# Attention output transposed by VectorE in 32x32 blocks and stored in four column stores a block; one load of three patterns in mixing

## The chip, the cores and the metric

The kernel runs on one core of one Trainium2 chip. The metric is the device time of one execution in microseconds (us), the median over runs. TensorE does matmuls and transposes, ScalarE and VectorE elementwise work and reductions, GpSimd some of both; SyncE issues most DMAs, from a queue that it works off in program order.

## The reference

A small encoder of one layer is run on a sequence of 2048 tokens and on one of 1024, all in float32, with a model width of 1024. A token's projection is split: 512 columns each of queries, keys and values for dilated attention (8 heads of 64), the rest for a gated unit and for attention over a memory. Dilated attention is what the change concerns:

```python
DILATED_PATTERNS = ((128, 1), (512, 4), (2048, 16))
for window, dil in DILATED_PATTERNS:
    radius = window // (2 * dil)          # 64 in all three
    o, lse = banded_attention(by_residue(q), by_residue(k), by_residue(v), radius)
w = jax.nn.softmax(jnp.stack(lses), axis=0)
o_a = jnp.einsum('pbsh,pbshd->bshd', w, jnp.stack(outs))
```

For dilation d the tokens are split by their residue modulo d, and within a residue each query attends to the keys at most 64 places away. The three outputs of a token are then mixed, with weights from the log-sum-exp of each. After that come a norm, the output product, a residual, and a layer of 16 experts where each expert chooses its tokens.

## The kernel before, in words

`build` (L2542) runs five phases one after the other, with a barrier of all engines between them: `memory_phase`, `project_phase`, `attend_phase`, `mix_phase`, `expert_phase`. The projection leaves queries and keys in DRAM already transposed (`qT`, `kT`: head dimension on the partitions, tokens along the row), values as `v`, token by token. Its own transposes by VectorE in 32x32 blocks are `turn32` (L576 to 578), stored by `store_turned` (L391 to 396).

`attend_phase` (L1050) works through 72 blocks of 128 queries, all eight heads of one block together (`attention_blocks`, L830). Their order: 16 blocks of dilation 1, 16 of dilation 4 and 16 of dilation 16 for the long sequence, then 8, 8 and 8 for the short one. A block of dilation 1 or 4 sees two chunks of 128 keys, one of dilation 16 sees one. In the short sequence a dilation-16 block holds two residues of 64 queries each (`per` is 2). A block is worked in two halves (`NU` = 144 units) of four heads, each head pair being numbered by `jj`.

Each engine has its program written out by hand, and they meet through semaphores:
- GpSimd gathers a block's queries out of the transposed ones, `first.gathered(c)` (L1180), three blocks ahead at most; each block's queries lie in the order that `Block128.queries` (L775) gives them, by residue modulo 16.
- TensorE, for unit n: `turn(n, jj)` transposes the probabilities (L1230), `scores(n + 2)` makes the scores two units ahead (L1220), `values(n, jj)` (L1243) multiplies by the values. The product comes out transposed: head dimension on the partitions, queries along the row of `ps_o`. In every second unit `back(c)` (L1251) transposes the block before back, four times 128x128, from the copy `oT` into the same `ps_o`.
- ScalarE, for unit n: copies transposed probabilities (`out_p`, L1291), in every second unit copies `ps_o` to `oT` (`out_oT`, L1285), and takes exponentials of units n+1 and n+2 (L1278).
- VectorE, for unit n: copies transposed probabilities (`out_p`, L1336), in every second unit (n odd, block n//2 - 1) copies the output to `o` (`out_o`, L1340), and masks the scores of unit n+2 (L1327; the memset L1323 stands before it). The mask of a block's first half waits until the store of the block four before has landed (L1321), since `o` has four buffers. The masks' minimum and the exponentials' sum go into 16 more columns of `o`, behind its 512.
- SyncE, for block c: `store(c)` (L1124) when `out_o(c)` is done, then `load_v(c + 4)` (L1120), the values of four blocks on. `Block128.outputs` (L818) gives a block's stores: one in dilation 1, four in dilation 4, one or two in dilation 16. `Block128.values` (L798) gives its loads: two, eight, and one or two. In the first blocks it also loads transposed queries and keys in pieces, and after block 9 the output weights, 4 MB (L1147).

Three DRAM tensors `o0`, `o1`, `o2` (3072 rows of 528) hold the three patterns' outputs token by token. `mix_phase` (L1367) goes through 24 tiles of 128 tokens: `Early.load_o` (L944) loads a tile from each of the three and one of `obc`; `Join` makes the weights (`shift`, `weigh`, `divide`, L989 to 1012), scales each pattern by its own (`scale`, L1014 to 1019), adds them and norms the result; TensorE transposes it and multiplies by `w_out` in three passes. The first two tiles' joining is done inside the attention phase already.

The rows of `masks` and the arrays handed to the kernel are made in `constants` (L2600) and `lay_out` (L2625), in NumPy.

Of the kernel before, what the change touches and what calls it, by code (L numbers as in the profile page):

```python
# [30 lines left out]
P = 128  # L31
# [290 lines left out]
def project_phase(nc, A, kmT, vm, w_hi, w_lo, tok, first):  # L322

    with Phase(nc, "prj") as ph:
# [55 lines left out]
        with nc.Block() as block:  # L380
# [169 lines left out]
            def _(dve):  # L550
# [120 lines left out]
                nc.vector.tensor_copy(*first.gathered(0)).then_inc(first.first_q, 1)  # L671
# [90 lines left out]
class Block128:  # L762
# [12 lines left out]
    def queries(self, qT):  # L775

        base = self.seq * SEQS[0]
        v = qT[:, :, base:base + SEQS[self.seq]].rearrange("p j (n d) -> p j d n", d=16)
        if self.dil == 1:
            return v[:, :, :, 8 * self.at:8 * self.at + 8]  # L780
        if self.dil == 4:
            v = v.rearrange("p j (m s) n -> p j s m n", s=4)[:, :, self.residue, :, :]
            return v[:, :, :, 32 * self.at:32 * self.at + 32]
        return v[:, :, self.residue:self.residue + self.per, :]
# [33 lines left out]
    def outputs(self, dram, o):  # L818

        base = self.seq * SEQS[0]  # L820
        rows = dram[base:base + SEQS[self.seq], :].rearrange("(n d) c -> n d c", d=16)
        if self.dil == 1:
            return [(rows[8 * self.at:8 * self.at + 8, :, :].rearrange("n r e -> r n e"), o)]
        if self.dil == 4:
# [33 lines left out]
class First:  # L858
# [63 lines left out]
    def gathered(self, c):  # L922

        b = self.blocks[c]
        shape = {1: dict(r=16), 4: dict(r=4), 16: dict(r=b.per)}[b.dil]
        return self.q[:, c % self.RQ, :, :].rearrange("p j (r n) -> p j r n", **shape), b.queries(self.qT)


class Early:
# [13 lines left out]

    def load_o(self, sp, A, t, u):  # L944
# [8 lines left out]
class Join:  # L953


    def __init__(self, nc, early, left):
# [13 lines left out]
        self.stat = own("stat", [P, 160])  # L970
        self.half = own("half", [P, 1])
# [17 lines left out]
    def shift(self, dve, t, u, n):  # L989

        nc, s, o3 = self.nc, self.s, self.early.o3
        dve.wait_ge(self.early.o_loaded[u], 64 * n)
# [10 lines left out]
    def divide(self, dve, t, u):  # L1003
# [8 lines left out]
        nc.vector.tensor_tensor(self.heads(self.wfin), self.heads(self.wts), self.over(self.rtot), ALU.mult).then_inc(s["wfin_sb"], 1)  # L1012

    def scale(self, dve, t, u, j):  # L1014
        if j == 0:
            dve.wait_ge(self.s["wfin_sb"], t + 1)
        v = self.early.o3[:, u, j, 0:D_A].rearrange("p (h c) -> p h c", h=HA)
        by = self.wfin[:, j * HA:(j + 1) * HA].rearrange("p (h one) -> p h one", one=1).broadcast_to([P, HA, HD])
# [31 lines left out]
def attend_phase(nc, A, w, early, join, first):  # L1050
# [15 lines left out]
    with Phase(nc, "att") as ph:  # L1066
# [12 lines left out]
        oT = ph.sb("oT", [P, 2, 4, P])  # L1079
# [13 lines left out]
        oT_sb, back_ps = ph.sem("oT_sb"), ph.sem("back_ps")  # L1093

        v_count, o_count = [], []
        for c, b in enumerate(blocks):
            n = 16 * len(b.values(A["v"], v[:, 0, :, :]))
            v_count.append(n + (v_count[c - RV] if c >= RV else 0))
            n = 16 * len(b.outputs(A[f"o{b.which}"], o[:, 0, :]))
# [10 lines left out]
        with nc.Block() as block:  # L1110
            @block.sync
            def _(sp):
# [11 lines left out]
                def store(c):  # L1124
                    sp.wait_ge(o_sb, c + 1)
                    for dst, src in blocks[c].outputs(A[f"o{blocks[c].which}"], o[:, c % RO, :]):
                        sp.dma_start(dst, src).then_inc(o_stored[c % RO], 16)
# [31 lines left out]
            def _(pool):  # L1159
# [12 lines left out]
                for c in range(1, NB):  # L1172
# [7 lines left out]
                    nc.gpsimd.tensor_copy(*gathered(c)).then_inc(q_set, 1)  # L1180
# [18 lines left out]
            def _(pe):  # L1199
# [58 lines left out]
                for n in range(NU):  # L1258
                    turn(n, 0)
                    turn(n, 1)  # L1260
                    if n % 2 and n > 1:
                        back(n // 2 - 1)
# [4 lines left out]
                back(NB - 1)  # L1267

            @block.scalar
            def _(act):  # L1270
# [25 lines left out]
                for n in range(NU):  # L1296
                    out_p(n)
                    if n % 2 == 0 and n:
                        out_oT(n // 2 - 1)
# [11 lines left out]
                out_oT(NB - 1)  # L1311

            @block.vector
            def _(dve):
# [434 lines left out]
def expert_phase(nc, A, affinity, slots, table, stored):  # L1749
# [18 lines left out]
    with Phase(nc, "exp") as ph:  # L1768
# [131 lines left out]
        with nc.Block() as block:  # L1900
# [507 lines left out]
            def _(pe):  # L2408
# [129 lines left out]
SCRATCH = dict(qT=(P, HA // 2, TOK), kT=(P, HA // 2, TOK), v=(KV_ROWS, D_A), obc=(TOK, D_B + D_C), o0=(TOK, O_COLS), o1=(TOK, O_COLS),  # L2538
               o2=(TOK, O_COLS), xn=(TOK, XN_COLS), y=(TOK, D))
# [60 lines left out]
def constants():  # L2600
# [12 lines left out]
    for which, d in enumerate((16, 4)):  # L2613
        n = P // d
        t = q % n * d + q // n
# [4 lines left out]
    masks[:, 6, :P] = np.where(np.abs(w[:, :P] - q) <= 64, 0, NEG)  # L2620
# [4 lines left out]
def lay_out(i):  # L2625
# [3 lines left out]
    a = {k: np.asarray(v) for k, v in i.items()}  # L2629
    return dict(  # L2630
        x=np.concatenate([a["x_prompt"][0], a["x_sample"][0]]), mem=np.concatenate([a["mem_prompt"][0], a["mem_sample"][0]]),
        w_in=a["w_in"][0], w_mem_kv=a["w_mem_kv"][0], w_out=a["w_out"][0], w_router=a["w_router"][0],
        w_gate=a["w_gate"][0], w_up=a["w_up"][0], w_down=a["w_down"][0],
        g_mix=cols(a["g_mix"]), g_mem=cols(a["g_mem"]), g_out=cols(a["g_out"]),
# [20 lines left out]
```

## Time and profile before

| | us |
|---|---|
| median of 3 runs | 3275.35 |
| lowest, highest | 3273.14, 3279.58 |
| the profiled execution, its own time | 3277.48 |
| its span | 3275.7 |
| TensorE busy in the span | 3155.2 (96%) |
| VectorE, ScalarE, GpSimd busy | 1692.1, 1401.0, 733.4 |

The profile is of one execution. Its time is that of the device, the span is from the first to the last instruction seen. The program moves 476.13 MB by DMA. The attention phase lies between about 800 and 1244 us of the span, mixing from 1246 to about 1595, the experts from there to the end. A row of the timeline tells start and length in us, engine, line of the kernel, operation, and what it writes and reads. `SPq` is an issue by SyncE's queue; its length is the time that the queue was held, not that of the transfer.

### The profile page before, as it was taken

What the parts mean: (1) busy time and instruction counts of PE and PEld (TensorE: products, weight loads), DVE (VectorE), ACT (ScalarE), POOL (GpSimd) and SP (SyncE); (2) the same over time, 40 slices, a digit from 0 to 9 for tenths busy, and PEclk for the clock granted to TensorE, in tenths of its full rate; (3) what the DMA queues carried; (4) which work ended last, traced back from release to release, by engine and by line L of the source; (5) the groups of instructions that cost most, each with busy time, mean ns of one, the idle gap of its engine ahead of it and who ended that gap; (6) DMA issues with size and microseconds to landing.
All of it is one profiled execution on the core that took longest, in us unless ns stands there. A gap on an engine that the chain in (4) does not pass through costs nothing. (4 is left out here: it accounts for less than half of the span.)

```text
span 3275.7 us, 52173 instructions
## 1 busy us (share of the span) xinstructions
PE 3155.2 (96%) x19180; PEld 2749.7 (84%) x19180; DVE 1692.1 (52%) x3635; ACT 1401.0 (43%) x2948; POOL 733.4 (22%) x752
## 2 busy tenths in 40 slices
PE   7999999997999998999589999999999999999997
PEld 5888888886777777888489999999999999999996
DVE  5455545544677774555554444444444344443555
ACT  4333333333788883333333333333333333333443
POOL 0111111113312451222123102222112222112332
PEclk9999999999999999999689999999999999999998
DMA  6221222224744545555347666777666777666895
GB/s 214 61 54 47 59 58 53 51 60 145 244 118 117 161 109 161 196 190 183 111 138 175 152 146 168 169 169 168 135 157 166 163 169 160 142 162 166 229 280 210
DMA packets 389120, 476.13 MB, mean 145 GB/s; under 512 B 131904, under 2 KB 268864, under 8 KB 388800
## 3 DMA queue, kind: packets, MB, share of 16 engines
q1 hardware_dynamic: 368192, 404.35, 46.3%
q0 software_dynamic: 20736, 69.22, 8.5%
q8 instruction: 120, 1.97, 0.3%
q14 instruction: 72, 0.59, 0.1%
HBM read 361.44 MB, written 112.00 MB: 145 GB/s over the span
## 5 line engine op out<-in xcount | busy, mean ns | idle before, releaser
L2183 DVE TENSOR_TENSOR exp_lo<-exp_stage,exp_hi 128x2048 fp32r<-128x2048 f32 x192 | 440.1, 2293 | 563.6 <-ACT exp_hi L1746 563.6
L1746 ACT ACTIVATE exp_hi<-exp_stage 128x2048 fp32r<-128x2048 f32 x192 | 366.4, 1909 | 9.3 <-PE exp_ps_t L2484 4.3
L2460 PE MATMUL exp_ps_g<-exp_xT_hi,exp_lo 128*128 128x384 f32 x1024 | 343.6, 336 | 7.5 <-DVE exp_lo L2183 6.4
L2460 PE MATMUL exp_ps_g<-exp_xT_hi,exp_hi 128*128 128x384 f32 x1024 | 343.0, 335 | 0.0
L2460 PE MATMUL exp_ps_g<-exp_xT_lo,exp_hi 128*128 128x384 f32 x1024 | 342.9, 335 | 0.0
L2460 PE MATMUL exp_ps_u<-exp_xT_hi,exp_lo 128*128 128x384 f32 x1024 | 342.3, 334 | 0.0
L2460 PE MATMUL exp_ps_u<-exp_xT_hi,exp_hi 128*128 128x384 f32 x1024 | 342.0, 334 | 0.0
L2460 PE MATMUL exp_ps_u<-exp_xT_lo,exp_hi 128*128 128x384 f32 x1024 | 342.0, 334 | 0.0
L1990 POOL DMA_INDIRECT scratch_y<-exp_area,route_slots x45 | 93.0, 2066 | 936.1 <-issue 900.5
L1278 ACT ACTIVATE att_prob<-att_prob,att_o 128x256 f32<-128x256 f32 (+1 forms) x576 | 265.9, 464 | 78.6 <-DVE att_o L1327 75.4
L1942 POOL DMA_INDIRECT exp_xe<-scratch_xn,exp_rows_of x180 | 214.5, 1191 | 103.8 <-issue 54.6
L2089 ACT ACTIVATE exp_hT_hi<-exp_hid 128x768 fp32r<-128x768 f32 x64 | 54.2, 847 | 409.2 <-DVE exp_hid L2222 409.2
L1327 DVE CUSTOM_DVE_ANT_0 att_prob<-att_ps_s,first_masks 128x256 f32<-128x256 f32 (+1 forms) x576 | 183.7, 375 | 34.9 <-issue 34.8
L2460 PEld LDWEIGHTS exp_ps_g<-exp_xT_hi,exp_lo 128*128 128x128 f32 x1024 | 192.9, 188 | 8.9 <-DVE exp_lo L2183 6.7
L2460 PEld LDWEIGHTS exp_ps_g<-exp_xT_lo,exp_hi 128*128 128x128 f32 x1024 | 192.9, 188 | 0.6
L2460 PEld LDWEIGHTS exp_ps_g<-exp_xT_hi,exp_hi 128*128 128x128 f32 x1024 | 192.8, 188 | 0.0
L2460 PEld LDWEIGHTS exp_ps_u<-exp_xT_hi,exp_lo 128*128 128x128 f32 x1024 | 192.2, 188 | 0.2
L2460 PEld LDWEIGHTS exp_ps_u<-exp_xT_lo,exp_hi 128*128 128x128 f32 x1024 | 192.2, 188 | 0.0
L2460 PEld LDWEIGHTS exp_ps_u<-exp_xT_hi,exp_hi 128*128 128x128 f32 x1024 | 192.2, 188 | 0.0
L2080 ACT ACTIVATE exp_act_g<-exp_ps_g 128x768 f32<-128x768 f32 x64 | 52.0, 813 | 283.6 <-PE exp_ps_g L2460 283.6
L2222 DVE TENSOR_TENSOR exp_hid<-exp_act_g,exp_ps_u 128x768 f32<-128x768 f32 x64 | 61.1, 954 | 199.1 <-PE exp_ps_u L2460 199.1
L1632 PE MATMUL mix_ps_y<-out_w_hi,mix_cT_lo 128*128 128x512 f32 x384 | 156.9, 409 | 2.4 <-DVE mix_cT_lo L1546 2.4
(344 smaller groups left out, 7218.2 us busy)
## 6 DMA issues: line engine op xcount, KB each, us to landing
exp_stage<-in_w_gate SPq DMA_DIRECT2D x256, 256.0 KB, 5.3
exp_stage<-in_w_up SPq DMA_DIRECT2D x256, 256.0 KB, 5.4
exp_stage<-in_w_down SPq DMA_DIRECT2D x256, 256.0 KB, 4.0
out_qT<-scratch_o SPq DMA_DIRECT2D x72, 264.0 KB, 3.1
first_v<-scratch_v SPq DMA_DIRECT2D x64, 256.0 KB, 4.0
scratch_xn<-mix_xn SPq DMA_DIRECT2D x24, 544.0 KB, 3.0
memory_x<-in_x SPq DMA_DIRECT2D x24, 512.0 KB, 3.4
first_v<-scratch_v SPq DMA_DIRECT2D x192, 64.0 KB, 2.2
```

Of the source, the lines that this page charges most:

```text
L1278: x_ = nc.scalar.activation(p, p, ACT.Exp, bias=o[:, c % RO, h:h + 1], scale=-1.0, accum_out=o[:, c % RO, HA + h:HA + h + 1])
L1327: x_ = nc.vector.tensor_tensor_reduce(out=prob[:, n % RP, jj, f, 0:b.W], in0=ps_s[:, n % 2, f, jj, 0:b.W], in1=masks[:, b.mask, 0:b.W], sc ...
L1632: x_ = nc.tensor.matmul(ps_y[:, j, :], a[:, u, k, :], b[:, k, j * 512:(j + 1) * 512], start=(n == 0), stop=(n == 3 * KC - 1))
L1746: self.nc.scalar.activation(self.hi[:, m % self.RW, :, :], self.stage[:, m % self.RS, :, :], ACT.Copy).then_inc(self.hi_sb, 1)
L1942: nc.gpsimd.indirect_dma_start(xe[:, e % 2, j, a * Q_COLS:(a + 1) * Q_COLS], None, quarters, bass.IndirectOffsetOnAxis(ap=rows_of[:, a, at ...
L1990: nc.gpsimd.indirect_dma_start(A["y"], bass.IndirectOffsetOnAxis(ap=slots[:, j, e:e + 1], axis=0), ye[:, j, :], None, compute_op=ALU.add). ...
L2080: nc.scalar.activation(act_g[:], ps_g[:, :, 0:S], ACT.Silu).then_inc(s["act_sb"], 1)
L2089: nc.scalar.activation(hT_hi[:, 2 * j:2 * j + 2, :], hid[:], ACT.Copy).then_inc(s["h_hi_sb"], 1)
L2183: nc.vector.tensor_tensor(w_lo[:, m % RW, :, :], stage[:, m % RS, :, :], w_hi[:, m % RW, :, :].bitcast(F32), ALU.subtract).then_inc(s["w_l ...
L2222: nc.vector.tensor_tensor(hid[:], act_g[:], ps_u[:, :, 0:S], ALU.mult).then_inc(s["hid_sb"], 1)
L2460: x_ = nc.tensor.matmul(ps[:, f, 0:S], a[:, m % RW, k, f * P:(f + 1) * P], b[:, k, :], start=(n == 0), stop=(n == 3 * KC - 1))
```

## The change

Queries of a block are gathered in another order: place 32 b + t of a block holds query 4 t + b, b being 0 to 3 (with two residues to a block: 32 b + t of a residue's 64 places holds query 2 t + b). Masks are made for that order. VectorE transposes `ps_o` straight into `o`, in 32x32 blocks, with the blocks' order changed on the way. TensorE's `back` and ScalarE's `out_oT`, with their tile and their semaphores, are gone. After the transpose, partition 32 a + t of `o` holds, for each b, 128 of the 512 output columns of query 4 t + b: those of quad a. The 16 columns beside them lie as the queries do.

A block's output is stored by five transfers: for each b one of 128 partitions x 128 columns, whose DRAM side is written as quad, query, column (4 x 32 x 128), and one of the 16 columns (b, t, column: 4 x 32 x 16). With two residues to a block there are four of the first kind and two of the second (2 x 32 x 16). The three DRAM tensors become one, `o`, of 3072 x 3 x 528, and mixing loads a tile's three patterns by one transfer of 6336 bytes a row. The columns of the output stand in another order (quads of 32 within each 128 first), so the rows of `w_out` and of `g_out` are permuted in the same way in `lay_out`, and each 32 columns get their head's weight from a wider tile, made by two instructions where there was one.

```diff
     def queries(self, qT):
         base = self.seq * SEQS[0]
-        v = qT[:, :, base:base + SEQS[self.seq]].rearrange("p j (n d) -> p j d n", d=16)
+        v = qT[:, :, base:base + SEQS[self.seq]]
         if self.dil == 1:
-            return v[:, :, :, 8 * self.at:8 * self.at + 8]
...
+            v = v[:, :, P * self.at:P * self.at + P]
+        elif self.dil == 4:
+            v = v.rearrange("p j (m s) -> p j s m", s=4)[:, :, self.residue, P * self.at:P * self.at + P]
+        elif self.per == 1:
+            v = v.rearrange("p j (m s) -> p j s m", s=16)[:, :, self.residue, :]
+        else:
+            return [v[:, j].rearrange("p (t b r) -> p r b t", b=QUADS // 2, r=16)[:, self.residue:self.residue + self.per, :, :] for j in range(4)]
+        return [v.rearrange("p j (t b) -> p j b t", b=QUADS)]
...
     def outputs(self, dram, o):
         base = self.seq * SEQS[0]
-        rows = dram[base:base + SEQS[self.seq], :].rearrange("(n d) c -> n d c", d=16)
+        rows = dram[base:base + SEQS[self.seq], self.which, :]
         if self.dil == 1:
-            return [(rows[8 * self.at:8 * self.at + 8, :, :].rearrange("n r e -> r n e"), o)]
-        if self.dil == 4:
-            return [(rows[32 * self.at:32 * self.at + 32, 4 * m + self.residue, :], o[32 * m:32 * m + 32, :]) for m in range(4)]
-        part = P // self.per
-        return [(rows[0:part, self.residue + r, :], o[r * part:(r + 1) * part, :]) for r in range(self.per)]
+            mine = [rows[P * self.at:P * self.at + P, :]]
+        elif self.dil == 4:
+            mine = [rows.rearrange("(m s) c -> s m c", s=4)[self.residue, P * self.at:P * self.at + P, :]]
+        else:
+            by_residue = rows.rearrange("(m s) c -> s m c", s=16)
+            mine = [by_residue[self.residue + r] for r in range(self.per)]
+        n = QUADS // self.per
+        pairs = []
+        for r, part in enumerate(mine):
+            lanes = slice(r * n * QR, (r + 1) * n * QR)
+            turned = part.rearrange("(t b) c -> b t c", b=n)
+            for b in range(n):
+                at = (r * n + b) * P
+                pairs.append((turned[b, :, 0:D_A].rearrange("t (a c) -> a t c", a=QUADS), o[:, at:at + P]))
+            pairs.append((turned[:, :, D_A:], o[lanes, D_A:]))
+        return pairs
...
     def load_o(self, sp, A, t, u):
-        for j in range(3):
-            sp.dma_start(self.o3[:, u, j, :], A[f"o{j}"][bass.ds(t * P, P), :]).then_inc(self.o_loaded[u], 16)
+        sp.dma_start(self.o3[:, u, :, :], A["o"][bass.ds(t * P, P), :, :]).then_inc(self.o_loaded[u], 16)
         sp.dma_start(self.obc[:, u, :], A["obc"][bass.ds(t * P, P), :]).then_inc(self.o_loaded[u], 16)
...
-                def back(c):
-                    pe.wait_ge(oT_sb, c + 1)
-                    for j in range(4):
-                        x_ = nc.tensor.transpose(ps_o[:, c % 2, j * P:(j + 1) * P], oT[:, c % 2, j, :], ident[:])
-                    x_.then_inc(back_ps, 1)
...
-                def out_oT(c):
-                    act.wait_ge(pv_ps, 4 * (c + 1))
-                    ge(act, back_ps, c - 1)
-                    nc.scalar.activation(oT[:, c % 2, :, :].rearrange("p j q -> p (j q)"), ps_o[:, c % 2, :], ACT.Copy).then_inc(oT_sb, 1)
...
                 def out_o(c):
-                    dve.wait_ge(back_ps, c + 1)
-                    nc.vector.tensor_copy(o[:, c % RO, 0:D_A], ps_o[:, c % 2, :]).then_inc(o_sb, 1)
+                    dve.wait_ge(pv_ps, 4 * (c + 1))
+                    nc.vector.transpose(o[:, c % RO, 0:D_A], ps_o[:, c % 2, :].rearrange("p (j b i) -> p b j i", j=4, b=QUADS)).then_inc(o_sb, 1)
...
-SCRATCH = dict(..., o0=(TOK, O_COLS), o1=(TOK, O_COLS), o2=(TOK, O_COLS), ...)
+SCRATCH = dict(..., o=(TOK, 3, O_COLS), ...)
```

## Rows read from the trace of the kernel before

**Rows 1.** The page, its first part: busy time of each engine over the span
```profile
PE 3155.2 (96%) x19180; PEld 2749.7 (84%) x19180; DVE 1692.1 (52%) x3635; ACT 1401.0 (43%) x2948; POOL 733.4 (22%) x752
```
**Rows 2.** Busy time by stretch: blocks 0-12, 16-30, 31-46, and mixing
```profile
core 0: us, PE busy (x) PEld busy (x) DVE busy (x) ACT busy (x) POOL busy (x), PEclk, DMA share, GB/s
815.85:900.40 84.55, 80.91 (x824) 63.25 (x822) 58.69 (x254) 66.47 (x228) 29.00 (x18) 1.00 0.78 246
928.29:1021.20 92.91, 92.91 (x956) 73.16 (x956) 68.09 (x296) 77.98 (x268) 15.02 (x14) 1.00 0.49 116
1021.20:1094.24 73.04, 69.92 (x714) 50.76 (x714) 54.20 (x338) 66.86 (x303) 17.14 (x16) 1.00 0.42 126
...
1260.00:1530.00 270.00, 270.00 (x1570) 217.39 (x1570) 149.70 (x378) 102.74 (x211) 71.36 (x78) 1.00 0.55 191
```
**Rows 3.** The timeline of TensorE over two half blocks: start us, us, line
```profile
905.53 1.09 PE L1243 MATMUL att_ps_o<-att_probT,first_v 128*64 128x128 f32 x16
...
907.48 0.60 PE L1251 MATMUL att_ps_o<-first_ident,att_oT 128*128 128x128 f32 x4
...
909.08 1.09 PE L1243 MATMUL att_ps_o<-att_probT,first_v 128*64 128x128 f32 x16
...
912.19 1.09 PE L1243 MATMUL att_ps_o<-att_probT,first_v 128*64 128x128 f32 x16
```
**Rows 4.** VectorE timeline: output copies of blocks 16, 29, 32, 45, 70
```profile
928.29 0.68 DVE L1340 COPY att_o<-att_ps_o 128x512 f32<-128x512 f32 x1
...
1014.96 0.68 DVE L1340 COPY att_o<-att_ps_o 128x512 f32<-128x512 f32 x1
...
1030.27 0.69 DVE L1340 COPY att_o<-att_ps_o 128x512 f32<-128x512 f32 x1
...
1089.62 0.69 DVE L1340 COPY att_o<-att_ps_o 128x512 f32<-128x512 f32 x1
...
1240.68 0.69 DVE L1340 COPY att_o<-att_ps_o 128x512 f32<-128x512 f32 x1
```
**Rows 5.** The timeline of ScalarE in a dilation-16 block
```profile
1050.79 0.58 ACT L1285 ACTIVATE att_oT<-att_ps_o 128x512 f32<-128x512 f32 x1
1051.26 0.40 ACT L1278 ACTIVATE att_prob<-att_prob,att_o 128x128 f32<-128x128 f32 x1
```
**Rows 6.** The timeline of SyncE: issues, merged where they follow on each other
```profile
816.56 0.60 SPq L1127 DMA_DIRECT2D scratch_o<-att_o  x1
...
929.00 1.73 SPq L1127 DMA_DIRECT2D scratch_o<-att_o  x4
930.77 3.69 SPq L907 DMA_DIRECT2D first_v<-scratch_v  x8
...
964.10 5.09 SPq L907 DMA_DIRECT2D first_v<-scratch_v  x8
...
1231.67 12.79 SPq L1127 DMA_DIRECT2D scratch_o<-att_o  x8
```
**Rows 7.** Two lines of the projection: duration ns min/median/max
```profile
L578 DVE STREAM_TRANSPOSE prj_qkv<-prj_qkv x48: 699/709/715, 80.6 to 784.8; 128x512 f32<-128x512 f32 x48
...
L395 SPq DMA_DIRECT2D scratch_kT<-prj_qkv x96: 596/603/2489, 96.2 to 792.1; - x96
```
**Rows 8.** The DMA view of 10 us with two stores and two loads whole
```profile
DMA packets 577, 1.08 MB, mean 108 GB/s; under 512 B 64, under 2 KB 64, under 8 KB 576
...
q1 hardware_dynamic: 576, 1.07, 33.5%
```
**Rows 9.** The DMA view of 1 us in the projection, packets of 128 B
```profile
DMA packets 647, 0.08 MB, mean 79 GB/s; under 512 B 647, under 2 KB 647, under 8 KB 647
...
q1 hardware_dynamic: 647, 0.08, 46.2%
```
**Rows 10.** DMA issues: KB each, median us from issue to landing
```profile
scratch_kT<-prj_qkv SPq DMA_DIRECT2D x96, 64.0 KB, 2.1
```
**Rows 11.** The waits, 815 to 900 us: us in total, times, longest
```profile
DVE att_spare L1323 <- DMA scratch_o<-att_o: 7.8, 3, 3.5
```

More of the change, by code:

```diff
@@ L670, in _ @@
                 dve.wait_ge(first.q_loaded[0], 16)
-                nc.vector.tensor_copy(*first.gathered(0)).then_inc(first.first_q, 1)
+                nc.vector.tensor_copy(*first.gathered(0)[0]).then_inc(first.first_q, 1)
             @block.tensor
@@ L777, in queries, with places @@
         base = self.seq * SEQS[0]
-        v = qT[:, :, base:base + SEQS[self.seq]].rearrange("p j (n d) -> p j d n", d=16)
+        v = qT[:, :, base:base + SEQS[self.seq]]
         if self.dil == 1:
-            return v[:, :, :, 8 * self.at:8 * self.at + 8]
-        if self.dil == 4:
-            v = v.rearrange("p j (m s) n -> p j s m n", s=4)[:, :, self.residue, :, :]
-            return v[:, :, :, 32 * self.at:32 * self.at + 32]
-        return v[:, :, self.residue:self.residue + self.per, :]
+            v = v[:, :, P * self.at:P * self.at + P]
[6 more added lines that the diff above has]
+        return [v.rearrange("p j (t b) -> p j b t", b=QUADS)]
+    def places(self, q):
+        if self.per == 1:
+            return [q.rearrange("p j (b t) -> p j b t", b=QUADS)]
+        return [q[:, j].rearrange("p (r b t) -> p r b t", b=QUADS // 2, r=self.per) for j in range(4)]
     def keys(self, kP, f, j):
@@ L924, in gathered @@
         b = self.blocks[c]
-        shape = {1: dict(r=16), 4: dict(r=4), 16: dict(r=b.per)}[b.dil]
-        return self.q[:, c % self.RQ, :, :].rearrange("p j (r n) -> p j r n", **shape), b.queries(self.qT)
+        return list(zip(b.places(self.q[:, c % self.RQ, :, :]), b.queries(self.qT)))
 class Early:
@@ L970, in __init__ @@
         self.stat = own("stat", [P, 160])
+        self.wide = own("wide", [P, 3, QUADS, 4])
         self.half = own("half", [P, 1])
@@ L1011, in divide @@
         dve.wait_ge(s["rtot_sb"], t + 1)
-        nc.vector.tensor_tensor(self.heads(self.wfin), self.heads(self.wts), self.over(self.rtot), ALU.mult).then_inc(s["wfin_sb"], 1)
+        for k in range(2):
+            x_ = nc.vector.tensor_tensor(self.wide[:].rearrange("p n (f k) j -> p n f k j", k=2)[:, :, :, k, :],
+                                         self.wts.rearrange("p (n j f) -> p n f j", n=3, f=2),
+                                         self.rtot.rearrange("p (one j f) -> p one f j", one=1, f=2).broadcast_to([P, 3, 2, 4]), ALU.mult)
+        x_.then_inc(s["wfin_sb"], 1)
     def scale(self, dve, t, u, j):
@@ L1016, in scale @@
             dve.wait_ge(self.s["wfin_sb"], t + 1)
-        v = self.early.o3[:, u, j, 0:D_A].rearrange("p (h c) -> p h c", h=HA)
-        by = self.wfin[:, j * HA:(j + 1) * HA].rearrange("p (h one) -> p h one", one=1).broadcast_to([P, HA, HD])
+        v = self.early.o3[:, u, j, 0:D_A].rearrange("p (h c) -> p h c", c=QR)
+        by = self.wide[:, j, :, :].rearrange("p a (j one) -> p (a j) one", one=1).broadcast_to([P, 4 * QUADS, QR])
         self.nc.vector.tensor_tensor(v, v, by, ALU.mult).then_inc(self.s["scaled3"], 1)
@@ L1098, in attend_phase @@
             v_count.append(n + (v_count[c - RV] if c >= RV else 0))
-            n = 16 * len(b.outputs(A[f"o{b.which}"], o[:, 0, :]))
+            n = 16 * len(b.outputs(A["o"], o[:, 0, :]))
             o_count.append(n + (o_count[c - RO] if c >= RO else 0))
@@ L1125, in store @@
                     sp.wait_ge(o_sb, c + 1)
-                    for dst, src in blocks[c].outputs(A[f"o{blocks[c].which}"], o[:, c % RO, :]):
+                    for dst, src in blocks[c].outputs(A["o"], o[:, c % RO, :]):
                         sp.dma_start(dst, src).then_inc(o_stored[c % RO], 16)
@@ L1179, in _ @@
                     ge(pool, scored, 2 * (c - RQ + 1))
-                    nc.gpsimd.tensor_copy(*gathered(c)).then_inc(q_set, 1)
+                    for to, v_ in gathered(c):
+                        x_ = nc.gpsimd.tensor_copy(to, v_)
+                    x_.then_inc(q_set, 1)
                     n = c - SPLIT_AT
@@ L1260, in _ @@
                     turn(n, 1)
-                    if n % 2 and n > 1:
-                        back(n // 2 - 1)
                     if n + AHEAD < NU:
@@ L1266, in _ @@
                     values(n, 1)
-                back(NB - 1)
             @block.scalar
@@ L1297, in _ @@
                     out_p(n)
-                    if n % 2 == 0 and n:
-                        out_oT(n // 2 - 1)
                     if n + 1 < NU:
@@ L2619, in constants @@
             masks[:, 3 * which + edge] = np.where(kept, 0, NEG)
-    masks[:, 6, :P] = np.where(np.abs(w[:, :P] - q) <= 64, 0, NEG)
+    masks[:, 6, :P] = np.where(np.abs(w[:, :P] - t) <= 64, 0, NEG)
     masks[:, 7, :P] = np.where(w[:, :P] // 64 == q // 64, 0, NEG)
```

19 lines of the change are left out of this document (8 added, 11 removed).

## The prediction, written before the changed kernel was run

> **What bounds the kernel now.** The page comes first: TensorE is busy for 96% of the span [rows 1], so only a stage where it can be shortened, or where it pauses, can give time back. The change touches the attention phase (about 816 to 1244 us) and the mixing phase behind it. The windows by stage say which engine to watch [rows 2]. In the dilation-4 blocks (928 to 1021 us) TensorE is busy for all of 92.91 us at full clock, ScalarE for 77.98, VectorE for 68.09. In the dilation-16 blocks it has pauses (69.92 of 73.04) and ScalarE is at 66.86. In mixing it is busy for all of 270 us, so mixing costs nothing unless its loads come late. The DMA share is 0.78 in the first dilation-1 blocks and about 0.5 later.
>
> Next the timeline, for the length of a half block [rows 3]. From one group of probability-times-value matmuls to the next is 3.55 us where the transposes back (L1251) stand between, and 3.11 us where they don't: a block is 6.67 us, and the transposes are 0.44 of it. VectorE's output copies, which come once a block, confirm it [rows 4]: 13 blocks of dilation 4 take 86.67 us, 6.67 each; 13 blocks of dilation 16 take 59.35, 4.57 each. These 4.57 us are a loop through three engines (VectorE masks, ScalarE takes the exponentials, TensorE turns them, VectorE copies them and then the output), and ScalarE's copy out_oT lies inside it with 0.47 us, start to start [rows 5].
>
> Last the queue of SyncE, since each store is issued there [rows 6]. In dilation 1 one store takes 0.60 us, in dilation 4 four take 1.73; the eight loads of values behind them take 3.69 us at best and 5.09 at worst (15 rounds, mean 4.14). So a dilation-4 block already holds the queue for 5.9 of 6.67 us.
>
> **The change, part by part.**
> TensorE's four transposes back go: 0.44 us a block in the 48 blocks of dilation 1 and 4. ScalarE's out_oT goes: 0.47 us of the loop in the 24 blocks of dilation 16 (the 0.60 of the transposes go there too, but TensorE isn't the bound). Together up to 21 + 11 = 32 us, if nothing else becomes the bound.
> VectorE's copy of 0.68 us becomes a transpose by 32x32 blocks of as many elements. The kernel has one in the projection, 0.709 us [rows 7], from SBUF; nothing shows one from PSUM with the blocks taken out of order. Bounds are 0.68 and twice 0.709; I take 0.71, the row of the same size. That is 0.03 x 24 = under 1 us in the loop.
> GpSimd's gather of queries keeps its size and gets other strides; it waits for scores with over 70 us of idle in 93 us [rows 2], so even doubled it is hidden, and the four pieces in eight blocks as well. In mixing, three loads become one of the same bytes (two issues fewer), and one more VectorE instruction of 24 elements is behind a busy TensorE. Weights, gains and masks are permuted on the host side of the layout. All nothing.
> The issues: a store becomes four transfers of 64 KB (128 runs of 512 B) and one of 8 KB (128 runs of 64 B); in the last eight blocks six in all. That is 368 issues for 152. What one costs isn't shown for this shape. Bounds are 0.43 us (the 66 KB stores of dilation 4) and 0.60 (the dilation-1 store, whose rows are split on the DRAM side as here, and the projection's 64 KB stores, 0.596 to 0.603 [rows 7]). I take 0.60, which both nearest shapes have, and 0.04 between issues: 3.2 us a block. In dilation 4 the queue then needs 3.2 + 4.14 + 0.04 = 7.4 us a block against 6.67 now and 6.23 for TensorE: it becomes the bound there.
> The packets: in a stretch with four transfers of 128 rows each (576 packets, 16 of 4 B per transfer among them) 33.5% of 16 engines in 10 us is 93 ns a packet [rows 8]; where there are only 128 B packets, 647 took 46.2% of 16 engines in 1 us, 11 ns each [rows 9]. In between, 512 B costs some 28 ns. A block's 512 and 128 packets are 512 x 28 + 128 x 11 = 15.7 us of engine time, against 128 x 93 = 11.9 now.
> How this is dealt over the engines decides most, and no row shows it. Every transfer of the trace has an outermost count that is a multiple of 16 on both sides (16 residues, 32 or 128 rows), and is ended by 16 small packets, one for each engine [rows 8]. The new stores have an outermost count of four on the DRAM side (four quads of columns, or four queries of a quad). If the outermost count is what is dealt, four engines carry each store: 15.7 / 4 = 4.0 us a block on those four, for 0.75 now. If it is dealt evenly, 1.0. I take four, since the 16 ends in the trace go with an outermost count of 16 in the dilation-1 store; the even deal is the rival.
> By the Trainium skill, DMA: Bandwidth & Descriptors, section "Why a DMA increments its semaphore by 16 and not by 1", a transfer uses the largest number of engines up to 16 that divides the slowest dimension of both sides, which gives four here; by the opposite reading the sum would be that of the even deal. That all transfers here end with 16 packets agrees with it, and no run shown yet has a count below 16.
>
> **The sum**, against the profiled execution (3277.48 us, span 3275.7; the median of the three runs is 3275.35, 2.1 lower). A store may be late by 4.9 us before it stops anything in dilation 1 and 4: the mask of block c+4 comes three half blocks after the output of block c (9.3 + 0.9 us from its start), the store starts at 0.7, its last issue 2.6 later, and lands 2.1 after that, as the projection's 64 KB stores do [rows 10].
> - Blocks 0 to 12, dilation 1: the engines are busy for 0.78 x 84.55 = 65.9 us [rows 2]; three such waits for stores, 7.8 us, stand in it already [rows 11]. On the four busiest 12 x (4.0 - 0.75) = 39 more make 105, 20 over the stretch; less 4.9 of slack and 5.6 of work that nobody waits for yet (the last block's stores and values, 4.0 + 1.6): +10.
> - Dilation 4, 15 rounds of the queue at 7.4 instead of 6.67: +11, less the slack: +6.
> - Dilation 16, 16 blocks: the four engines need 4.0 + 0.74 for the values = 4.74, against 4.57: +3.
> - Second sequence: dilation 1, 8 blocks at -0.44: -3.5. Dilation 4, 8 x 0.73 - 4.9: +1. Last eight: while six stores go with two loads, a round is 8 x 0.64 = 5.1 us against 4.57, four times: +2.
> - End: SyncE leaves the phase at 1244.46, 3.8 us after the output copy of block 70 starts (1240.68, the copy before the last) [rows 6, 4]. With the change two rounds of six issues follow that point, 0.7 + 2 x 3.84 = 8.4: +4.6.
> In all +23: 3300.5 for the profiled execution, 3298 against the median.
> Its own spread: if an issue costs 0.43, the queue needs 6.5 us in dilation 4, the slack covers that, and both stages of it gain 0.44 a block: about +1, 3277. With packets under load at 40 ns and longer rounds, +40, 3315.
>
> **The rivals.**
> 1. The even deal with cheap issues: the stores cost 0.25 us more per engine and block, 0.47 x 5 = 2.35 us of the queue. Then the 32 us come, less 3 in the congested start, 2 at the end, 2 in the last eight: -25, 3250. For it: four stores in 1.73 us. Against it: 0.60 for every split shape. It decides where both hold: sixteen engines and a round below 6.5 us.
> 2. The even deal with issues of 0.60: -2.5 for blocks 0 to 12, +6, -7.5 for dilation 16, then -3.5, +1, +2, +4.6: 0, so 3275. The queue alone eats the gain.
> 3. A transpose from PSUM at twice 0.709: 0.7 more in each of 24 loops, +17 on whichever case holds. The row of the same size speaks against it; it only widens the range upward.
>
> **How the numbers follow.** Four engines, as forecast: 0.65, of which 0.05 end faster, 0.05 within the bound, 0.55 slower. Rival 1: 0.19, all faster. Rival 2: 0.16, by thirds faster, same (0.07) and slower. The bound is 0.2%, 6.5 us, about what a measurement of this kernel can tell from no change. Together 0.29 faster, 0.12 same, 0.59 slower. The range reaches from 3258 to 3318: it leaves out most of rival 1 and the worst of the load. The forecast's own range is 3277 to 3315. The number is 3298.
>
> **What the profile would show.** No L1251 and L1285; a STREAM_TRANSPOSE near 0.71 us. Output transposes 7.4 us apart in the dilation-4 blocks (6.23 if the queue keeps up), 4.7 in dilation 16 (4.1 if the deal is even). SyncE with no wait for VectorE in dilation 4, each store near 0.60. VectorE waiting before its memset (L1323) for scratch_o, far over 7.8 us. In a stretch with only new stores, four small end packets per transfer, not 16, and a low DMA share. The prediction is wrong if blocks of dilation 4 come at 6.23 us, or if the first twelve take less than 84 us.

## The result, and the profile after

| | before | changed |
|---|---|---|
| median of the runs, us | 3277.19 (4 runs) | 3297.99 (4 runs) |
| lowest, highest | 3273.14, 3279.58 | 3294.06, 3298.54 |
| the profiled execution; its span | 3277.48; 3275.7 | 3297.97; 3296.2 |

The ratio is 1.0064, with a 95% interval from 1.0048 to 1.008: slower by 16 to 26 us. The later runs have their ratios against further runs of the kernel before; with e9 to e12 there were 26 of these, with a median of 3276.65.

The stages below go from VectorE's output of one block to that of another (L1340 before, L1348 after), the last one to SyncE's last issue of the phase. The right columns are runs described further down.

| blocks | before | changed | forecast for it | e3_quad | e9_best |
|---|---|---|---|---|---|
| 0 to 12, dilation 1 | 84.6 | 98.3 | +10 | 88.7 | 81.7 |
| 12 to 31, mostly dilation 4 | 125.3 | 128.9 | +6 | 131.5 | 116.5 |
| 31 to 46, dilation 16 | 68.5 | 71.0 | +3 | 60.3 | 60.4 |
| 46 to 55, short sequence, dilation 1 | 59.7 | 62.1 | -3.5 | 61.1 | 57.4 |
| 55 to 63, dilation 4 | 52.6 | 51.4 | +1 | 51.3 | 49.6 |
| 63 to 70, two residues a block | 34.2 | 32.8 | +2 | 34.1 | 32.6 |
| 70 to the last issue | 3.8 | 9.0 | +4.6 | 9.0 | 9.2 |

With a start 1.2 us later, the attention phase ends 26.1 us later (1270.6 for 1244.5). Mixing is then 2.5 us shorter and the experts 3.0, in a profile of each; the experts' part varies by as much between runs of kernels that differ in nothing there, so this is not shown to be an effect of the change.

The busy times by stretch of the changed kernel; they answer to [rows 2] (blocks 0-12, 16-30, 30-46).
```profile
core 0: us, PE busy (x) PEld busy (x) DVE busy (x) ACT busy (x) POOL busy (x), PEclk, DMA share, GB/s
817.01:915.29 98.28, 80.89 (x772) 62.05 (x770) 58.14 (x253) 61.05 (x216) 29.63 (x18) 0.91 0.67 205
942.93:1039.81 96.88, 87.39 (x900) 67.00 (x898) 67.22 (x295) 70.67 (x252) 15.81 (x15) 1.00 0.48 114
1039.81:1115.19 75.38, 62.21 (x648) 45.32 (x648) 51.91 (x338) 60.29 (x288) 16.47 (x17) 0.98 0.46 118
```
TensorE has lost its transposes, and it bounds single blocks only (those that take 6.23 us, such as 7 to 11 and 14 to 18): it idles for 17 us of the first stretch, where it idled for 3.6, and for 9.5 in dilation 4, where it idled for none.

Within the first stretch four blocks in a row lose most: blocks 3 to 6 take 11.3, 11.1, 10.9 and 8.0 us, 12.4 more in all than before. Block 12 loses 4.4 more (13.46 for 9.09), and the other seven gain 0.44 each. The waits also cost clock. The granted clock of the stretch is 0.91 of full speed, where it was 1.00. TensorE's rows before and after its first long wait (start, length, what ended the wait):
```profile
829.81 1.09 PE L1268 MATMUL att_ps_o<-att_probT,first_v 128*64 128x128 f32 x16
...
841.21 1.97 PE L1268 MATMUL att_ps_o<-att_probT,first_v 128*64 128x128 f32 x16 [5.11 <-ACT att_probT L1302]
843.12 1.97 PE L1255 MATMUL att_ps_p<-first_ident,att_prob 128*128 128x128 f32 x8
```
The same 16 matmuls take 1.97 us instead of 1.09: the clock granted is half of full, 0.50 from 839.5 to 846.2 us, the lower of its two levels (1.2 GHz for 2.4). So TensorE is busy for 80.9 us in the stretch, as before, though it has 5.3 us of transposes less to do. Nearly all that block 13 is longer is clock: after a wait of 7.3 us its groups take 1.97, 1.97 and 2.02 us, and the block 8.97 instead of 6.23.

What VectorE waits for, from the waits of the whole phase (us in total, times, longest); before it was 7.8 us, three times [rows 11]. 
```profile
DVE att_spare L1331 <- DMA scratch_o<-att_o: 60.6, 31, 8.2
```
Its new output instruction, from the view of the tile att_o (ns min/median/max of its duration, then start of the first and last):
```profile
L1348 DVE STREAM_TRANSPOSE att_o<-att_ps_o x72: 705/706/712, 817.0 to 1262.2; 128x512 f32<-128x512 f32 x72
```
The transpose from PSUM costs 0.706 us, as the one of the projection does [rows 7], and the mask waits for stores 31 times. That is where the time went. 

SyncE's queue shows one reason why the stores are late. Its timeline, which answers to [rows 6] (start in us, length, line and count of the issues merged):
```profile
824.70 9.29 SPq L1150 DMA_DIRECT2D scratch_o<-att_o  x5
...
894.41 0.58 SPq L1170 DMA_DIRECT2D out_w_out<-in_w_out  x1
896.34 12.53 SPq L1150 DMA_DIRECT2D scratch_o<-att_o  x5
908.91 1.49 SPq L927 DMA_DIRECT2D first_v<-scratch_v  x2
...
946.95 2.84 SPq L1150 DMA_DIRECT2D scratch_o<-att_o  x5
949.84 3.74 SPq L927 DMA_DIRECT2D first_v<-scratch_v  x8
953.62 2.85 SPq L1150 DMA_DIRECT2D scratch_o<-att_o  x5
956.51 3.75 SPq L927 DMA_DIRECT2D first_v<-scratch_v  x8
...
1155.27 7.20 SPq L1150 DMA_DIRECT2D scratch_o<-att_o  x5
```
In dilation 4 the queue never rests: five stores and eight loads, 6.67 us a round at best and 7.0 in the mean of ten (925.00 to 995.01 us), where TensorE needs 6.23. In the first blocks, where the queries and keys are still being loaded, three blocks' stores hold it for 9.3, 8.4 and 8.2 us (824.70 and on). Behind the 4 MB of output weights (issued at 894.41) the five stores hold it for 12.5 us instead of 2.9, and behind the first loads of mixing for 7.2 (1155.27). The view of the line that issues the stores has both sides of this, the usual issue and the longest (ns min/median/max):
```profile
L1150 SPq DMA_DIRECT2D scratch_o<-att_o x368: 526/540/5829, 817.7 to 1269.9; - x184
```
The DMA view shows how a store is dealt. At the end of the phase (1258 to 1272 us) the stores of three blocks and nothing else are issued; the first line is the engines' busy share in 40 slices.
```profile
DMA  3232233322233211232322233312223311223321
...
DMA packets 2136, 0.89 MB, mean 63 GB/s; under 512 B 451, under 2 KB 2136, under 8 KB 2136
...
q1 hardware_dynamic: 2136, 0.89, 27.4%
...
scratch_o<-att_o SPq DMA_DIRECT2D x12, 64.0 KB
scratch_o<-att_o SPq DMA_DIRECT2D x6, 4.0 KB
```
The share of the engines stays at one to three tenths, 27.4% in the mean, about a quarter of sixteen. Six of the stores have 64 runs of 64 B, 384 packets; of the 451 under 512 B, 67 are left to end 18 stores, where 16 each would be 288 and four (two for the small ones) are 60. Which engine took a packet is not in the trace.

### The profile page after: what moved, and what is told of

The parts are those of the page before. It is cut to its first block and busy times, and to the rows that moved or that the text cites. A ratio compares the mean times of both kernels' runs of the same rounds, so it can differ in the third digit from the quotient of the medians.

```text
span 3296.2 us, 51635 instructions
## 1 busy us (share of the span) xinstructions
PE 3129.7 (95%) x18892; PEld 2727.0 (83%) x18892; DVE 1688.8 (51%) x3659; ACT 1367.5 (41%) x2876; POOL 736.2 (22%) x776
## 5 line engine op out<-in xcount | busy, mean ns | idle before, releaser
L1268 PE MATMUL att_ps_o<-att_probT,first_v 128*64 128x128 f32 x1920 | 142.5, 288 | 54.8 <-ACT att_probT L1302 52.9
L1268 PEld LDWEIGHTS att_ps_o<-att_probT,first_v 128*64 128x64 f32 x1920 | 106.2, 141 | 96.7 <-ACT att_probT L1302 67.7
```

Source lines behind the costliest of these rows:

```text
L1268: x_ = nc.tensor.matmul(ps_o[f * HD:(f + 1) * HD, c % 2, j * P:(j + 1) * P], v[:, c % RV, k, (2 * j + f) * HD:(2 * j + f + 1) * HD], probT ...
```

## The experiments

The main result first: how stores are dealt, and how full SyncE's queue is, each with and without.

| us, median | queue full in dilation 4 | two loads instead of eight |
|---|---|---|
| outermost count 4 | 3298.0 (changed) | 3286.8 (e11) |
| outermost count 32 | 3285.1 (e3) | 3269.3 (e12) |

**e1_wide.** The stores' DRAM side in 16 x 8 rows; wrong rows, so the mixed output is wrong.
```diff
+            if self.per == 1:
+                split = part.rearrange("(n r) c -> r n c", r=16)
+                for b in range(n):
+                    pairs.append((split[:, :, b * P:(b + 1) * P], o[:, b * P:(b + 1) * P]))
+                pairs.append((split[:, :, D_A:], o[:, D_A:]))
+                continue
```


> The changed kernel with the same five stores, runs and bytes in blocks 0 to 63, but the DRAM side cut into 16 x 8 rows instead of 4 x 32 (outermost count 16). The runs go to other rows of the block, so the mixed output is of wrong tokens; the last eight blocks are left as they are. Theory (a store with an outermost count of four is carried by four engines, and this is most of the loss): 16 end packets per store, blocks 0 to 12 in 79 to 82 us instead of 98.3, dilation 16 at 4.1 to 4.2 us a block, waits for stores (60.6 us in the changed kernel) under 10 us; only the queue of SyncE is left in dilation 4 (6.3 to 6.8 us a block). Time 3264, between 3258 and 3272. Rival (the five issues on SyncE's queue are the cost, however the packets are dealt): within 5 us of the changed kernel, 3293 to 3303. Rival (short runs of 512 and 64 B are slow as such): the same, 3293 or more.

Measured: 3292.87 us, ratio 1.0048 (1.0031 to 1.0065). The theory's 3264 missed by 29 us; the time lies where the rivals put it. The DMA view of 97 us of it:
```profile
DMA packets 14265, 10.41 MB, mean 107 GB/s; under 512 B 4316, under 2 KB 10972, under 8 KB 14252
...
first_v<-scratch_v SPq DMA_DIRECT2D x99, 64.0 KB, 2.0
scratch_o<-att_o SPq DMA_DIRECT2D x55, 64.0 KB
first_v<-scratch_v SPq DMA_DIRECT2D x1, 256.0 KB, 2.9
scratch_o<-att_o SPq DMA_DIRECT2D x13, 8.0 KB
```
Of 4316 small packets 13 x 128 = 1664 are runs of 64 B, and 100 loads end with 16 each; 1052 are left for the 68 stores (55 of 64 KB and these 13), 15.5 each. So the deal is as the theory has it, and dilation 16 shows its price: 61.9 us for 15 blocks, 4.0 a block, where the changed kernel takes 71.0. But dilation 4 took 133.7 us, longer than before. The issues are longer than in the changed kernel, 0.60 us for 0.54 (medians of all 368), and a round of the queue is 7.5 us in the mean. Why they are longer stays open. It isn't the number of engines alone: here the first store of a dilation-4 block takes 0.54 and the four behind it 0.60, all of a count of 16; in e3 the store of the 16 columns, of a count of four, takes 0.60 too; and in e4 one store of a count of 16 takes 0.54. Its line of issues, to be set beside that of the changed kernel above:
```profile
L1156 SPq DMA_DIRECT2D scratch_o<-att_o x368: 523/598/2702, 819.5 to 1263.4; - x184
```
The deal by itself is no cure while the queue is full.

**e2_before_narrow.** The kernel before with an outermost count of four; the output is of wrong tokens.
```diff
-            return [(rows[8 * self.at:8 * self.at + 8, :, :].rearrange("n r e -> r n e"), o)]
+            mine = dram[base + P * self.at:base + P * self.at + P, :]
+            return [(mine.rearrange("(n r) e -> r n e", r=4), o)]
```
(and the same cut for dilation 16 of the long sequence)

> The kernel before, with its one store of a dilation-1 block and of a dilation-16 block of the long sequence cut 4 x 32 rows on the DRAM side instead of 16 x 8 or 128: same number of issues, same bytes, long runs, outermost count four (rows within a block change places, so the output is of wrong tokens). Theory (dealt over four engines): a store takes 128 x 93 / 4 = 3.0 us of those engines instead of 0.75, so blocks 0 to 12 take 95 to 105 us instead of 84.55 and the phase ends 10 to 20 us later: 3287 to 3297. In dilation 16 3.0 + 0.7 is less than 4.57, so nothing there. Rival (issues or short runs are the cost): neither is changed, so within 3 us of the kernel before.

Measured: 3297.54 us, 1.0061 (1.0044 to 1.0078), with no issue added and no run shortened, at the upper end of what was expected. VectorE's waits for stores, 7.8 us before [rows 11], are
```profile
DVE att_spare L1326 <- DMA scratch_o<-att_o: 35.1, 15, 7.7
```
Blocks 0 to 12 took 97.5 us, and the short sequence's dilation 1 64.7 for 59.7. Dilation 16, where nothing was expected, took 70.5 for 68.5. One line's outermost count costs as much here as the whole change does.

**e3_quad.** The main stores cut by quad: the same bytes and the same runs.
```diff
+            if self.per == 1:
+                for a in range(QUADS):
+                    pairs.append((part[:, a * P:(a + 1) * P].rearrange("(t b) c -> t b c", b=n),
+                                  o[a * QR:(a + 1) * QR, 0:D_A].rearrange("t (b c) -> t b c", b=n)))
+                pairs.append((turned[:, :, D_A:], o[lanes, D_A:]))
+                continue
```


> The changed kernel, its output right, with the four main stores of blocks 0 to 63 cut by quad of partitions instead of by query: 32 partitions x 4 x 512 B to 32 x 4 rows, so that the outermost count is 32 on both sides; the store of the 16 columns stays at four. Theory: the main stores are dealt over 16 engines, a block costs each 1.0 to 1.3 us: like the wide run, 3258 to 3275. If only how many partitions a store reads matters (32 instead of 128), it is slower than the wide run by over 5 us. Rival (issues, short runs): 3293 to 3303.

Measured: 3285.14 us, 1.003 (1.002 to 1.0039). Above the range, and 7.7 us under e1, so that 32 partitions to a store cost nothing. Its queue in dilation 4:
```profile
990.87 3.17 SPq L1156 DMA_DIRECT2D scratch_o<-att_o  x5
994.09 4.43 SPq L933 DMA_DIRECT2D first_v<-scratch_v  x8
998.56 3.16 SPq L1156 DMA_DIRECT2D scratch_o<-att_o  x5
1001.76 3.71 SPq L933 DMA_DIRECT2D first_v<-scratch_v  x8
```
3.17 us for the stores and 3.71 to 4.43 for the loads make rounds of 7.0 to 7.7 here, and over all of dilation 4 the mean is 7.4. That is the very round that the prediction had; the changed kernel has 7.0, since its stores are issued faster.

**e4_one_store.** One store of 128 rows a block (two in the last eight), columns in the wrong order.
```diff
+            if self.per == 1:
+                pairs.append((part.rearrange("(n r) c -> r n c", r=16), o))
+            else:
+                pairs.append((part, o[lanes, :]))
```


> The changed kernel with one store of 128 rows of 2112 B per block (two in the last eight), cut 16 x 8, instead of five or six; the columns land in the wrong order, so the output is wrong. It leaves the engines' part of the change alone. Theory: the 32 us of the sum come, less a little in the first blocks where the DMA engines are full anyway: 6.23 us a block in dilation 1 and 4, 4.1 in dilation 16, time 3240 to 3250. If the transpose by VectorE or the new gather cost something on the path, it is over 3255.

Measured: 3247.39 us, 0.9909 (0.9893 to 0.9926). The engines' part of the change is worth some 28 us of the 32, with 6.23 us a block in dilation 1 and 4 and 4.00 in dilation 16. What is lost is lost by the stores.

**e5 to e8: one load of values.** To free the queue and still compute the same, keys were taken in the order of the tokens, with masks to match.
```diff
-            return v.rearrange("p (r n) -> p r n", r=16)[:, :, n:n + 16].rearrange("p r (c n) -> p c r n", c=2)
+            return v.rearrange("p (r n) -> p r n", r=16)[:, :, n:n + 16].rearrange("p r (c n) -> p c n r", c=2)
...
+        if self.dil != 16:
+            flat = dram[KV_BASE[self.seq] - PAD:KV_BASE[self.seq] + s + PAD, :].rearrange("(x s) e -> s x e", s=self.dil)[self.residue]
+            x = PAD // self.dil + P * self.at - 64
+            pairs.append((v, flat[x:x + 2 * P, :].rearrange("(c p) e -> p c e", c=2)))
```


> The changed kernel, its narrow stores (outermost count four) kept, but the values of a dilation-1 or dilation-4 block loaded by one transfer instead of two or eight: keys are taken in the order of the tokens, so the rows of a block lie at one stride. Output right. The queue of SyncE then needs some 3.5 us a block and bounds nothing, and the narrow deal is left by itself. Theory (both count in the changed kernel, and overlap): dilation 4 at 6.23 to 6.5 us a block instead of 6.8, dilation 16 unchanged at 4.7, start unchanged: 3284 to 3291. Rival (the queue is the whole loss): 3262 to 3272. Rival (the narrow deal is the whole loss): 3295 to 3300, like the changed kernel.

> The quad stores of the run e3_quad (outermost count 32) and the one load of values per block of dilation 1 and 4, output right: neither narrow stores nor a full queue, in all but the last eight blocks. Theory: dilation 4 at 6.23 us a block, dilation 16 at 4.0, so some 12 us less than e3_quad in the long sequence's dilation 4 and 4 to 6 in the short one's: 3264 to 3271, faster than the kernel before. If the matmuls read keys more slowly in the new order, blocks are longer than 6.23 us by as much.

> e6_quad_one_load with the 4 MB load of the output weights cut in eight of 512 KB, one after each of the blocks 9 to 16. In e3_quad an issue behind the 4 MB was held for 6 us, and two blocks came 10 us late together. Theory (issues are held while the rings are full of an earlier large transfer): blocks 12 and 13 lose 1 to 2 us instead of 10: 6 to 9 us less than e6_quad_one_load, 3256 to 3264. Rival (the bytes have to pass anyway): no gain over e6.

> The kernel before with the same two edits, one load of values per block of dilation 1 and 4 and the output weights in eight pieces, output right. TensorE bounds its blocks at 6.67 us and its queue is not full, so only the stalls in blocks 5, 12 and 13 can go: 3 to 5 us less than before, 3270 to 3272. If it gains over 8 us, the two edits are worth as much without the change, and e7's lead is not the change's.

Measured: 3339.43, 3326.12, 3324.89 and 3349.73 us: all four missed by 48 to 80 us, and for one reason, which e6's expectation had named. TensorE's timeline in e6, in dilation 4:
```profile
959.88 1.09 PE L1269 MATMUL att_ps_o<-att_probT,first_v 128*64 128x128 f32 x16
960.91 1.10 PE L1256 MATMUL att_ps_p<-first_ident,att_prob 128*128 128x128 f32 x8
961.93 2.00 PE L1246 MATMUL att_ps_s<-first_kP_long,first_q 64*128 64x256 f32 x8
963.87 1.09 PE L1269 MATMUL att_ps_o<-att_probT,first_v 128*64 128x128 f32 x16
```
The same in e3:
```profile
964.56 1.09 PE L1274 MATMUL att_ps_o<-att_probT,first_v 128*64 128x128 f32 x16
965.59 1.09 PE L1261 MATMUL att_ps_p<-first_ident,att_prob 128*128 128x128 f32 x8
966.61 1.13 PE L1251 MATMUL att_ps_s<-first_kP_long,first_q 64*128 64x256 f32 x8
```
The scores of a half block (four matmul calls, eight rows of the trace) take 2.00 us instead of 1.13: neighbouring keys now lie 160 elements apart in dilation 1 and 640 in dilation 4 (96 and 384 in the short sequence), where they lay side by side in runs of 8 or 32. A block takes 7.93 us. So these runs say nothing of the queue, and e7 nothing of the spread load: at that pace there was no stall to take away. They do show the deal once more, in dilation 16, where keys are untouched and the queue is light: 70.4 us with narrow stores (e5), 61.2 with wide ones (e6). And at the same pace e5 still stalls in blocks 5, 12 and 13 (10.6, 9.6 and 8.8 us), e6 in none of them.

**e11 and e12: two loads of other rows.** Keys untouched, the values of dilation 4 wrong.
```diff
-                n = PAD // 16 + 32 * self.at - 16 + 32 * c
-                for m in range(4):
-                    pairs.append((v[32 * m:32 * m + 32, c, :], rows[n:n + 32, 4 * m + self.residue, :]))
+                n = PAD // 16 + 32 * self.at - 16 + 8 * c
+                pairs.append((v[:, c, :], rows[n:n + 8, :, :].rearrange("n r e -> r n e")))
```


> The changed kernel, its stores of outermost count four kept, with the eight loads of values of a dilation-4 block replaced by two of 256 KB of other rows (same bytes, wrong values, so the output is wrong) and the keys untouched. It is the cell narrow deal, free queue. Theory: the queue needs 5 x 0.58 + 1.3 = 4.2 us, the four engines 4.6 + 1.9 = 6.5: dilation 4 at 6.3 to 6.6 us a block, dilation 16 still 4.7, the start as in the changed kernel: 3286 to 3293. If the queue was all that bounded dilation 4, 6.23 us a block there.

> e3_quad with the same two loads of other rows instead of eight (output wrong): the cell wide deal, free queue. Theory: dilation 4 at 6.23 us a block, dilation 16 at 4.0, start and end as in e3_quad: 11 us less in the long sequence and 4 in the short one, 3268 to 3273.

Measured: 3286.79 (1.0029, 1.0019 to 1.0039) and 3269.31 (0.9978, 0.9968 to 0.9988), both times as expected. Blocks 12 to 31 took 118.5 and 117.6 us, so that in dilation 4 it was the queue that bounded; the four engines alone let it run, at 6.23 us a block where e11's expectation had 6.3 to 6.6. Freeing the queue is worth 11 us with narrow stores and 16 with wide ones, the wider deal 13 and 17.5.

**e9_best and e10_before_spread.** e3_quad with half of the dilation-4 values loaded by one transfer, and the output weights in eight pieces; and the kernel before with the pieces alone.
```diff
+                if c == 0:
+                    pairs.append((v[:, c, :], rows.rearrange("n (m s) e -> s m n e", s=4)[self.residue, :, n:n + 32, :]))
+                    continue
...
-                        sp.dma_start(w_out[:], A["w_out"].rearrange("(k p) c -> p k c", p=P)).then_inc(w_loaded, 16)
+                        sp.dma_start(w_out[:, k, :], A["w_out"][k * P:(k + 1) * P, :]).then_inc(w_loaded, 16)
```


> e3_quad with the keys in their old order again (the new one made a score matmul 608 ns instead of 376 in the runs e5 to e8), the first chunk of values of a dilation-4 block loaded by one transfer of four runs of 32 rows (outermost count four, 256 KB) and the second by four as before, and the 4 MB of output weights in eight pieces; output right. The queue then needs 5 x 0.64 + 0.6 + 4 x 0.47 = 5.7 us a block in dilation 4, the four engines 2.7 + 0.75 + 1.2 = 4.7. Theory: dilation 4 at 6.23 us (7.5 in e3_quad), blocks 12 and 13 within 3 us of 6.23 each: 3256 to 3268, faster than the kernel before. If the queue isn't the bound of dilation 4 in e3_quad, 3278 or more.

> The kernel before with the output weights in eight pieces and nothing else: the stalls of blocks 12 and 13 (3.6 us together) go, TensorE keeps 6.67 us a block: 3269 to 3273. It is the control for e9_best: what lies between the two is the changed output path.

Measured: e9 3260.84 us, 0.9949 (0.9931 to 0.9967): faster than the kernel before by 11 to 23 us. e10 3271.94, 0.9994 (0.9983 to 1.0004): no difference from before that can be told. Of e9's lead, 11 us are over e10, which has the same pieces; they are the changed output path together with the merged load. The waits for stores in e9:
```profile
DVE att_spare L1342 <- DMA scratch_o<-att_o: 12.2, 9, 2.7
```
Its stretches of blocks 0 to 12 and 12 to 31 in the busy times by stretch (columns as above):
```profile
815.90:897.60 81.70, 76.52 (x770) 58.79 (x768) 58.16 (x254) 61.46 (x217) 27.64 (x17) 0.98 0.72 209
897.60:1014.10 116.50, 115.72 (x1204) 89.26 (x1201) 90.20 (x401) 95.22 (x343) 20.47 (x19) 1.00 0.58 152
```
TensorE is busy again for 115.72 of 116.50 us. Blocks 12 and 13 take 6.23 us each, where they took 13.46 and 8.97 in the changed kernel and 13.76 and 9.15 in e3: the stall behind the 4 MB is gone once they no longer come in one piece. The control shows it without the other edits: in e10 the two blocks take 6.67 us each, for 9.09 and 7.89 before. A round of the queue in dilation 4 is 5.7 us at best and 6.4 in the mean of ten (937.73 to 1001.97 us), so in the mean it is still not under TensorE's 6.23; that the slack of the stores covers the rest is argued, not shown.

## Why the prediction was right

The time, 3298, is met to the microsecond, which is partly luck: the phase came out 3 us later than the sum had it, and mixing and experts 5.5 earlier.

- What the engines give back: right. TensorE's pace is 6.23 us, the loop of dilation 16 is 4.00 instead of the 4.1, VectorE's transpose 0.706, and e4 shows 28 us when nothing else stands in the way. GpSimd's gather and the one load in mixing cost nothing.
- The deal over four engines: right, and shown three ways (end packets, e2, and dilation 16 at 4.7 against 4.0 us a block). The 28 ns for a packet of 512 B fits: with it the sum had 4.74 us for a block of dilation 16, and 4.7 came. In the stretch at the end 27.4% of 16 engines in 14 us is 61 us, and less 5 for 451 small ones it is 33 ns for each of 1685; but four engines alone can be busy for 25% at most, so if four carry them these times overlap in part, and 33 is too high for what a packet costs. The rule of the Trainium skill, DMA: Bandwidth & Descriptors, section "Why a DMA increments its semaphore by 16 and not by 1", agrees with the end packets of these runs: about four for an outermost count of four (67 for 18 stores, by the rule 60), about sixteen for one of 16 (15.5 in e1).
- The queue of SyncE as the bound of dilation 4: right in kind, shown by e11, and too dear in this kernel. The term that was off is the 0.60 us of an issue: it measured 0.54, so that a round took 7.0 us in the mean and not 7.4, and 3.6 us were lost where the sum had 6. With 0.60, as in e3, 6.2 were lost. (Block 13 has 1.1 of the 3.6; it belongs to the stall behind the weights.)
- The start: +13.7 instead of +10. The sum counted the time of the DMA engines alone. It took TensorE's clock as full, and after each of the long waits TensorE ran at half of it: some 6 us of the stretch (80.9 us busy, where twelve blocks at 6.23 are 74.8). It also missed that issues are held up: five stores took the queue for 9.3 us in the first blocks and for 12.5 behind the weights. How much that adds is not shown; e2, with one store a block, loses 12.9 us in the same stretch.
- The short sequence's dilation 1: the largest miss, and of the wrong sign, +2.4 instead of -3.5. The step that failed took the 0.44 us for granted in all eight blocks; blocks 54 and 55 took 10.25 and 8.54 us, behind the first loads of mixing, issued at block 51, and five stores that held the queue for 7.2 us; 2.3 us of block 55 are TensorE at half clock after a wait of 4.1 us. Its dilation 4 and last eight blocks came out 2.2 and 3.4 us better than forecast (gains of 1.2 and 1.4 where the sum had losses), and the end 0.6 worse.
- The rival with an even deal and issues of 0.60, put at 3275, is e3: 3285. It was priced too low in the start (+4.1 for -2.5) and in the short sequence's dilation 1 (+1.4 for -3.5), where stores wait behind large loads.

Left open in part: why blocks 54 and 55 lose 1.6 us in e9 and 6 in e12, whose stores are the same. TensorE waits for 1.6 us in e9 and keeps its clock; in e12 it waits for 3.5, and block 55 then runs at half clock, 2.5 us of the difference. Why the wait itself is longer is open, and so is how much of the time of the last eight blocks, narrow in all runs with the change but e4, is due to the deal.

## What to carry to other kernels

Before a store is cut in pieces, look at two things that no busy time shows: how long the issuing queue is held in a round of the loop, with the new issues counted in, and the outermost count of both sides of the transfer. Here 28 us of real gain on the engines turned into a loss of 21 by 216 more issues and an outermost count of four; the same bytes cut the other way, with three issues a round merged away and the big load in pieces, gave 16 us. A stall costs more than its wait: TensorE came back from the long ones at half clock. A big load in one piece is no cheap neighbour for small stores that something waits for.

## What was not expected of the hardware

- Issues of stores of the same 64 KB take 0.54 us (median) in the changed kernel and 0.60 in e1 and e3; what decides it is open.
- Issues are held while the engines are behind a large transfer: one of the stores behind the 4 MB load took 5.8 us to issue in the changed kernel, and a load behind it 6.1 in e3; with the 4 MB in eight pieces (e9) no issue of the phase took over 2.6.
- When TensorE came back from waits of 3.0, 4.1, 5.1 and 7.3 us in the changed kernel, its granted clock was half of full, and a group of matmuls took up to 1.97 us instead of 1.09; after a wait of 1.6 us in e9 it stayed full.
- A float32 matmul of 64 x 128 by 64 x 256 takes 608 ns where its 256 columns are read at a stride of 96 to 640 elements (e6), against 376 ns in runs of 8 or 32 side by side (e3). These are median durations of 768 rows, which overlap in the pipeline; a third of the rows, those of dilation 16, have 128 columns and untouched keys.
